# Output projection of a hybrid decoder layer: seven half-size products in place of eight

### What is the reference?

```python
        o_b = head_rmsnorm(o_b, hgrn_norm_w[l]) * jax.nn.silu(hg.astype(jnp.float32))

        mixed = jnp.concatenate([o_a, o_b], axis=-1).astype(x.dtype)
        x = x + mixed @ w_out[l]          # (512 x 2048) @ (2048 x 2048)
    return rmsnorm(x, final_norm_w)
```

### What does the change do?

The output projection becomes a scheme of the Strassen kind (seven products of half-size blocks). The inputs `mixed` are cut into halves of tokens and of features, the weights into halves of rows and of columns; sums and differences of the input blocks (`S1` to `S4`) are made by VectorE, those of the weight blocks by VectorE too: a block is loaded into one of two staging slots (`added`) and added in place to the piece that an earlier product used (`wslot`). Each product is made in two halves of 512 columns, so there are 14 steps of 4 pieces each, and a piece serves two token tiles, 12 matmuls. Steps 3, 4, 5, 7, 8, 9, 10 and 12 (counted from 0) need an addition for each of their 4 pieces. Results go to four pairs of banks and are added to or subtracted from one or two blocks of `y` by `take`; some products go on in a bank that holds an earlier one. Steps 6 to 13 also carry parts of the final norm. The two token tiles of the last step are run one after the other.

```diff
+OPERANDS = [("S1", 0), ("A11", 0), ("S3", 0), ("S2", 0), ("A11", 1), ("S3", 1), ("A12", 0), ("A22", 0), ("S4", 0),
+            ("A12", 1), ("S1", 1), ("S2", 1), ("S4", 1), ("A22", 1)]
+SUMS = [("S3", 0), ("S1", 0), ("S2", 0), ("S3", 1), ("S4", 0), ("S1", 1), ("S2", 1), ("S4", 1)]
+PRODUCTS = [("Z", "A11"), ("W", "A12"), ("X", "A11"), ("Y", "S1"), ("X", "S2"), ("W", "A22"), ("Y", "S4"), ("X", "S3"),
+            ("Y", "S1"), ("Z", "S2"), ("W", "A22"), ("Y", "S4"), ("Z", "S3"), ("X", "A12")]
+ADDS_ON = (4, 6, 7, 9, 11, 12)
+TAKEN_FIRST = {4: 2, 5: 1, 6: 3, 7: 4, 8: 6, 9: 0, 10: 5, 11: 8, 12: 9, 13: 7}
+WEIGHTS = [[(1, 0, 0, False)], [(0, 1, 0, False)], [(0, 0, 0, False)], [(0, 0, 1, True)], [(0, 1, 1, True)],
+           [(0, 1, 0, True)], [(0, 1, 1, False)], [(0, 0, 1, True)], [(1, 0, 0, False), (1, 0, 1, True)],
+           [(1, 1, 1, True)], [(1, 1, 0, True)], [(1, 1, 1, False)], [(1, 0, 1, True)], [(1, 1, 0, False)]]
+TAKES = [[(0, 2, 1)], [(0, 0, 1)], [(0, 0, 1)], [(1, 1, 1)], [(0, 1, -1)], [(1, 0, 1)], [(0, 1, 1)],
+         [(1, 0, 1), (1, 1, -1)], [(1, 3, 1)], [(0, 3, -1)], [(1, 2, 1)], [(0, 3, 1)], [(1, 2, 1), (1, 3, -1)], [(0, 2, 1)]]
+NPROD = len(PRODUCTS)
+QP = 4
+NF = NPROD * QP
...
+        def wslot(q):
+            return raw[:, q, :, :] if q < RAW else feat[:, 8 + 2 * (q - RAW):10 + 2 * (q - RAW), :]
+        def added(g):
+            return feat[:, 12 + 2 * (g % 2):14 + 2 * (g % 2), :]
...
+            def load(idx, q):
+                if WEIGHTS[idx][0][3]:
+                    g = adds_before(idx, q)
+                    if g >= 2:
+                        sp.wait_ge(add_ok, g - 1)
+                    sp.dma_start(added(g), block_rows(WEIGHTS[idx][0], q)).then_inc(add_in[g % 2], 16)
+                else:
+                    if idx == 1 and q >= RAW:
+                        sp.wait_ge(op_lo, op_count("S4", 0))
+                    else:
+                        sp.wait_ge(lo_ok, F_N + ((idx - 1) * QP + q if idx > 1 else q + RAW) + 1)
+                    sp.dma_start(wslot(q), block_rows(WEIGHTS[idx][0], q)).then_inc(chain_in[q], 16)
+                    if len(WEIGHTS[idx]) > 1:
+                        g = adds_before(idx, q)
+                        sp.wait_ge(add_ok, g - 1)
+                        sp.dma_start(added(g), block_rows(WEIGHTS[idx][1], q)).then_inc(add_in[g % 2], 16)
...
+            sp.wait_ge(op_lo, op_count("A22", 1))
+            for q in range(RAW):
+                load(3, q)
+            for t in range(2, NT):
+                sp.dma_start(y[t], x[t * P:(t + 1) * P, :]).then_inc(x2_in[t], 16)
+                load(3, t)
+            for idx in range(4, NPROD):
+                for q in range(QP):
+                    load(idx, q)
...
-            group(G_F, True, before=lambda p: pe.wait_ge(mix_lo, PK * (p + 1)))
-            with pe.Fori(0, 2) as i:
-                group(i + (G_F + 1), True)
-            group(G_F + 3, True, pieces=range(HP))
-            by_tile(G_F + 3, range(HP, NP))
+            def out_piece(idx, q, halves=(0, 1)):
+                bank, name = PRODUCTS[idx]
+                for kk in range(PK):
+                    k = q * PK + kk
+                    for a in halves:
+                        hi, lo = stationary(name, k, a)
+                        for j, (left, right) in enumerate(((hi, w_hi[:, q, kk, :]), (hi, w_lo[:, q, kk, :]),
+                                                           (lo, w_hi[:, q, kk, :]))):
+                            mm = pe.matmul(banks[bank][a][:, :], left, right,
+                                           start=(k == 0 and j == 0 and idx not in ADDS_ON),
+                                           stop=(k == KT // 2 - 1 and j == 2), skip_group_check=True)
+                return mm
+            pe.wait_ge(norm_ok, 16)
+            for idx in range(NPROD):
+                name = PRODUCTS[idx][1]
+                if idx in (2, 3):
+                    for c in (2 * idx - 4, 2 * idx - 3):
+                        pe.wait_ge(free[c], G_F)
+                if idx in TAKEN_FIRST:
+                    pe.wait_ge(taken, TAKEN_FIRST[idx] + 1)
+                for q in range(QP):
+                    if q % 2 == 0:
+                        pe.wait_ge(op_lo, op_count(name, q // 2))
+                    pe.wait_ge(lo_ok, F_N + idx * QP + q + 1)
+                    if idx < NPROD - 1:
+                        out_piece(idx, q).then_inc(piece_done, 1)
+                    else:
+                        mm = out_piece(idx, q, (0,))
+            mm.then_inc(half_done, 1)
...
+            for q in range(QP):
+                mm = out_piece(NPROD - 1, q, (1,))
+            mm.then_inc(half_done, 1)
...
+            def out_split(f):
+                if f >= NF:
+                    return
+                idx, q = f // QP, f % QP
+                if idx == 0:
+                    act.wait_ge(raw_in[q % RAW], 16 * (F_N // RAW + q // RAW + 1))
+                else:
+                    if WEIGHTS[idx][-1][3]:
+                        act.wait_ge(add_ok, adds_before(idx, q) + 1)
+                    else:
+                        act.wait_ge(chain_in[q], loads_through(idx))
+                act.wait_ge(piece_done, F_N + f - SPL + 1)
+                src = raw[:, q % RAW, :, :] if idx == 0 else wslot(q)
+                act.activation(w_hi[:, q, :, :], src, ACT.Copy).then_inc(hi_ok, 1)
...
+            def out_split(f):
+                if f >= NF:
+                    return
+                idx, q = f // QP, f % QP
+                src = raw[:, q % RAW, :, :] if idx == 0 else wslot(q)
+                dve.wait_ge(hi_ok, F_N + f + 1)
+                dve.tensor_tensor(w_lo[:, q, :, :], src, w_hi[:, q, :, :], ALU.subtract).then_inc(lo_ok, 1)
...
+            def add(f):
+                idx, q = f // QP, f % QP
+                if idx >= NPROD or not WEIGHTS[idx][-1][3]:
+                    return
+                g = adds_before(idx, q)
+                dve.wait_ge(add_in[g % 2], 16 * (g // 2 + 1))
+                if idx == 8:
+                    dve.wait_ge(chain_in[q], loads_through(8))
+                if g >= QP:
+                    dve.wait_ge(add_ok, g - QP + 1)
+                dve.tensor_tensor(wslot(q), wslot(q), added(g), ALU.add).then_inc(add_ok, 1)
+            def take(idx):
+                def f():
+                    dve.wait_ge(piece_done, F_N + (idx + 1) * QP)
+                    if idx:
+                        dve.wait_ge(taken, idx)
+                    for half, quarter, sign in TAKES[idx]:
+                        for a in range(2):
+                            t = 2 * half + a
+                            if idx < 4 or idx in (5, 7):
+                                dve.wait_ge(x2_in[t], 16)
+                            o = y[t][:, quarter * GW:(quarter + 1) * GW]
+                            mm = dve.tensor_tensor(o, o, banks[PRODUCTS[idx][0]][a][:, :],
+                                                   ALU.add if sign > 0 else ALU.subtract)
+                    mm.then_inc(taken, 1)
+                return f
+            p0, p1, p2 = slice(0, D // 2), slice(D // 2, D), slice(D // 2 + GW, D)
+            pq = slice(D // 2, D // 2 + GW)
...
+            def weigh(t, cols, n):
                 def f():
                     dve.wait_ge(fn_in, 16)
-                    dve.wait_ge(y_sq, 12)
-                    step(dve.tensor_tensor(y[c][:, 0:3 * GW], y[c][:, 0:3 * GW], fnb[:, 0:3 * GW], ALU.mult))
+                    dve.wait_ge(yss, n)
+                    step(dve.tensor_tensor(y[t][:, cols], y[t][:, cols], fnb[:, cols], ALU.mult))
                 return f
-            for p in range(NP):
-                split(G_F + 3, p)
-                if 1 <= p <= NT:
-                    weigh(p - 1)()
-            for c in range(NT):
-                wait_bank(dve, G_F + 3, c)
-                residual(3)(c)
-                dve.wait_ge(yss, c + 1)
-                step(dve.tensor_reduce(rsum[:, c:c + 1], rs[:, 4 * c:4 * c + 4], mybir.AxisListType.X, ALU.add))
-                dve.sem_inc(ysum, 1)
-                step(dve.tensor_tensor(y[c][:, 3 * GW:], y[c][:, 3 * GW:], fnb[:, 3 * GW:], ALU.mult))
-                dve.wait_ge(yrt, c + 1)
-                step(dve.reciprocal(rsum[:, c:c + 1], rsum[:, c:c + 1]))
+            def pre(t, n):
+                def f():
+                    dve.wait_ge(yss, n)
+                    a = rs[:, 4 * t:4 * t + 1]
+                    if t < 2:
+                        step(dve.tensor_tensor(a, a, rs[:, 4 * t + 1:4 * t + 2], ALU.add))
+                    step(dve.tensor_scalar(rsum[:, t:t + 1], a, 1.0 / D, EPS, ALU.mult, ALU.add))
+                    dve.sem_inc(y_pre, 1)
+                return f
+            todo = {0: [low("A12", 1), summed("S1", 1)], 1: [low("S1", 1)], 2: [summed("S2", 1)], 3: [low("S2", 1)],
+                    4: [summed("S4", 1)], 5: [low("S4", 1)], 6: [low("A22", 1)],
+                    38: [pre(2, 3), pre(3, 4)],
```

(216 more changed lines are left out.)

2 lines of the change are left out of this document (1 added, 1 removed).

### What did one profiled run look like?

How to read it: one execution, slowest core, us unless ns; L and a number is a source line. 1 busy time by engine, 2 the same in 40 slices (tenths; PEclk the granted TensorE clock), 3 DMA queues, 4 the chain that set the end, 5 groups by cost and what they waited for, 6 DMA issues and landing times.

```text
span 939.5 us, 12245 instructions
## 1 busy us (share of the span) xinstructions
PE 925.7 (99%) x4529; PEld 769.5 (82%) x4529; DVE 471.7 (50%) x788; ACT 368.3 (39%) x526; POOL 15.0 (2%) x31
## 2 busy tenths in 40 slices
PE   7999999999999999999999999999999999999996
PEld 4887888888888888888888888888888888888885
DVE  6642532227374553733576877777854442232353
ACT  6521612224252624424334544646435342322314
POOL 6000000000000000000000000000000000000000
PEclk9999999999999999999999999999999999999998
DMA  7252243332223222223322222222232355332224
GB/s 273 55 152 68 68 114 110 90 90 67 71 87 90 68 74 82 67 68 111 93 88 68 68 68 68 67 73 61 68 90 68 108 210 198 102 100 89 89 68 179
DMA packets 43858, 89.90 MB, mean 96 GB/s; under 512 B 4709, under 2 KB 4745, under 8 KB 42665
## 3 DMA queue, kind: packets, MB, share of 16 engines
q1 hardware_dynamic: 41042, 87.05, 30.8%
q10 hardware_dynamic: 2776, 2.31, 0.8%
HBM read 85.16 MB, written 4.19 MB: 95 GB/s over the span
## 4 chain that ended last, share of the span: by engine, by line
PE 97%; DVE 1%; ACT 1%; DMA 1%; issue 0%; SPq 0%; DVEq 0%; ACTq 0%
PE main L322 84%; PE sc L367 6%; PE po L391 2%; PE st L378 1%; PE po L394 1%; DVE feat L922 1%; DMA feat<-in_x 1%; PE st L356 0%; PE st L458 0%; PE st L457 0%; PE sc L437 0%; DVE w_lo L768 0%; ACT feat L600 0%; PE po L403 0%; PE sc L403 0%; PE sc L404 0%
## 5 line engine op out<-in xcount | busy, mean ns | idle before, releaser
L768 DVE TENSOR_TENSOR w_lo<-raw,w_hi 128x1024 fp32r<-128x1024 f32 x144 | 176.4, 1226 | 293.0 <-ACT w_hi L519 292.6
L519 ACT ACTIVATE w_hi<-raw 128x1024 fp32r<-128x1024 f32 x144 | 152.2, 1057 | 350.2 <-PE main L322 312.0
L322 PE MATMUL main<-h_hi,w_hi 128*128 128x512 f32 x640 | 258.3, 404 | 0.0
L322 PE MATMUL main<-h_hi,w_lo 128*128 128x512 f32 x640 | 250.4, 391 | 0.0
L322 PE MATMUL main<-h_lo,w_hi 128*128 128x512 f32 x640 | 249.3, 390 | 0.0
L322 PE MATMUL main<-w_hi,h_hi 128*128 128x512 f32 x512 | 202.7, 396 | 0.7 <-DVE h_lo L929 0.7
L322 PE MATMUL main<-w_hi,h_lo 128*128 128x512 f32 x512 | 200.7, 392 | 0.0
L322 PE MATMUL main<-w_lo,h_hi 128*128 128x512 f32 x512 | 200.3, 391 | 0.0
L322 PEld LDWEIGHTS main<-h_hi,w_lo 128*128 128x128 f32 x640 | 120.1, 188 | 26.5
L322 PEld LDWEIGHTS main<-h_hi,w_hi 128*128 128x128 f32 x640 | 120.4, 188 | 22.6
L322 PEld LDWEIGHTS main<-h_lo,w_hi 128*128 128x128 f32 x640 | 120.6, 188 | 22.3
(11 more groups left out here) (162 smaller groups left out, 607.4 us busy)
## 6 DMA issues: line engine op xcount, KB each, us to landing
raw<-in_w_in SPq DMA_DIRECT2D x112, 512.0 KB, 3.7
raw<-in_w_out SPq DMA_DIRECT2D x32, 512.0 KB, 3.7
feat<-in_x SPq DMA_DIRECT2D x6, 1024.0 KB, 7.8
val<-in_x SPq DMA_DIRECT2D x2, 1024.0 KB, 8.4
feat<-in_final_norm_w SPq DMA_DIRECT2D x1, 1024.0 KB, 9.4
out_y<-val SPq DMA_DIRECT2D x2, 512.0 KB, 2.7
out_y<-val ACTq DMA_DIRECT2D x2, 512.0 KB, 3.8
out_y<-feat SPq DMA_DIRECT2D x2, 512.0 KB, 2.7
```

Source lines behind the costliest of these rows:

```text
L322: mm = pe.matmul(main[c][:, :], a, b, start=(k == 0 and j == 0), stop=(k == KT - 1 and j == 2))
L519: act.activation(w_hi[:, q % SPL, :, :], raw[:, q % RAW, :, :], ACT.Copy).then_inc(hi_ok, 1)
L768: dve.tensor_tensor(w_lo[:, q % SPL, :, :], raw[:, q % RAW, :, :], w_hi[:, q % SPL, :, :], ALU.subtract).then_inc(lo_ok, 1)
```

### How fast was the old version?

| stretch, us | TensorE busy | VectorE busy | ScalarE busy | granted clock | DMA GB/s |
|---|---|---|---|---|---|
| whole span | 925.7 | 471.7 | 368.3 | 0.995 | 96 |
| 780 to 840 | 60.0 | 16.1 | 14.7 | 1.00 | 117 |
| 840 to 900 | 60.0 | 20.3 | 17.5 | 1.00 | 96 |
| 900 to 920 | 20.0 | 11.1 | 5.6 | 1.00 | 27 |
| 920 to 939.5 | 11.5 | 7.4 | 6.5 | 0.86 | 216 |

### Faster or slower?

The kernel now needs 0.59% more time.

The changed kernel takes 945.54 us (median of 4 runs, 944.91 to 945.61) against 939.57 us: a ratio of 1.0059, 95% interval 1.0047 to 1.0071. It is 6.0 us slower. The execution profiled here took 944.91 us and has a span of 943.2 us. The profile of before shows an execution that is 1.7 us longer than its median (other executions of that kernel have a span of 937.8 us at 939.54 us); that lies ahead of the output projection, which starts at 757.2 us there and at 755.5 us here.

What follows compares the result with a forecast made beforehand. It took TensorE to set the output projection's time, if operands keep up: from 939.57 us, 21.8 us saved against 23 us of stalls and 2 to 3 us of late end, giving 943 us, range 935 to 950.

Steps and rivals of the forecast that it cites:

- The saving on TensorE: Output projection: 672 of 768 matmuls remain, so TensorE could finish 21.8 us sooner if its operands keep up.
- The loop at 3.6 us a piece: Pieces needing an addition: VectorE's addition, ScalarE's copy and VectorE's split take about 3.6 us, against 2.72 us of matmuls.
- The stalls: TensorE waiting for weight pieces: 7 us in products 3 to 5, 12 in 7 to 10, 4 in the last; sum 23.
- a late start: Products 3 to 5: their first staged block, 3.7 us of transfer, starts late; counted within that stretch's 7 us of stalls.
- The late end: Kernel end: VectorE and ScalarE finish two tiles while TensorE ends and reach the others late, 2 to 3 us more.

### Why was the prediction right?

It forecast 943 us, slower, in a range of 935 to 950; 945.54 us was measured.

**The main cause.** The seven products save 96 of 768 matmuls, 21.8 us of TensorE, and TensorE stalls give 20.9 us of it back. What sets the pace in these stalls is a loop: the weight additions were put in such an order that VectorE adds a piece, ScalarE copies the sum to its rounded part, and VectorE must wait for that copy before it can do anything else. One round takes 3.49 us where a piece feeds TensorE for 2.72 us. With the addition moved one piece further ahead, and nothing else changed, the kernel took 934.69 us instead of 945.54, about half of the stalls; the other half was then held by the loads of weight blocks into two slots (below). With the additions left out but for two columns it took 924.16 us. The rest of the loss, 6.3 us, lies at the end: the time from TensorE's last matmul to the end of the span grew from 8.4 to 14.7 us.

**The saving on TensorE, 21.8 us: right.** With the stalls removed (addition two pieces ahead, staged transfers cut to a quarter) the 672 matmuls took 152.6 us from first start to last, 0.2274 us each.

**The loop at 3.6 us a piece: right in kind, 3.49 us by measurement.** The sum had counted whole durations of 1.23 us; in the trace an operation on VectorE starts 1.14 us after the one ahead of it where nothing is waited for, so the tail of one lies under the next. The Trainium skill, "Perfetto Trace Analysis", section "Optimizing Scalar/DVE Operations", says that the write-acknowledgement half of an instruction's overhead overlaps with the next instruction; the trace agrees, by 0.08 us of 1.22.

**The stalls, 7 us in products 3 to 5, 12 in 7 to 10, 4 at the last, in sum 23: 20.9 measured.** Step 6 starts at 830.16 us, 9.3 us later than 24 pieces of 2.72 us from 755.54; step 11 at 893.37 us, 8.8 us more; the rest is 2.7 us. So the sum was right to 2 us, while its parts were off by 2.3, 3.2 and 1.3 us with different signs; that these partly cancel in the sum is luck. In the first stretch VectorE also waited 2.2 us for the first staged block, until 785.27 us, a late start that the forecast had named.

**The late end, 2 to 3 us: the step that was mis-sized; it measured 6.3 us.** The prediction had VectorE and ScalarE finishing two tiles while TensorE ends. They begin only when the last split is done and the product before is taken (924.1 us), with TensorE's last matmul at 928.5; each tile is another chain between the two engines of 4.35 us, and the last tile's addition comes at 935.36 us instead of 929. With these two finishes cut to 32 columns the kernel took 940.74 us, 4.8 us less. Of the other 1.5 us the trace of that run shows that tile 0 is still added late, at 927.76 us, so that tile 1 comes 2.15 us after the start of the last matmul. The end was put some 4 us too low and the stalls 2 us too high, and the two errors partly cancel: that the total of 943 us came within 2.5 us of the measured time is in part luck.

**What the prediction did not say: there was a second limit behind the first.** With the loop out of the way VectorE waited 14.5 us for staged blocks, and 10.7 us of stalls were left, 5.5 of them in the two steps around the first staged blocks; with the staged transfers cut to a quarter as well the kernel took 923.82 us. In the order of the change the same cut is worth only 2.6 us. VectorE's amount of work, the obvious suspect busy for 137 us of the projection where it had been for 60.5, is not a limit: the run of 923.82 us holds the same 136 us of it, beside 152.9 us of TensorE. Whether more slots, or loading the rows of `x` at another time than the first staged blocks, would have helped was not tried.

### What carries over to other kernels?

When matmuls are saved by work on other engines, work out the chain of one piece, not the busy sums: two engines that hand a piece back and forth in program order cost the sum of their steps (3.49 us here), although neither is busy for more than 2.4 us of it. Put an independent operation between a producer's instruction and the one that waits for the answer; here that is one index, worth 10.9 us. And look at the end of the kernel on its own: what is queued ahead of the last tile on the finishing engines adds to the time even when the last matmul comes no later.

### What did the runs show of the hardware?

- On VectorE two operations of 128x1024 float32 with nothing to wait for start 1.14 us apart though each is shown with 1.22 us; across the hand-off to ScalarE and back the whole duration counts (1.25 us from the start of the addition to that of the copy). The Trainium skill, "VectorE: DVE Perf Modes", section "The TRN2 errata — SBUF-src ops pay a fixed extra latency per instruction", gives (N + 151) / 0.96 ns for such an operation, by which an estimate for 1024 columns is 1224 ns; the trace agrees on the duration, and shows the shorter step besides.
- A 512 KB block of weights landed 3.9 us after its issue (median), 4.5 us with the addition two pieces ahead, where the stretch from 780 to 905 us moved 227 GB/s for 211. The traffic of the stretch alone does not set it: with the staged blocks cut, other 512 KB blocks of the same kind took 3.8 us at 117 GB/s in the changed kernel's order and 4.7 us at 127 GB/s with the addition two pieces ahead. The blocks of 128 KB landed after 2.4 us. A quarter of the bytes took over half of the time, so a chain of load, add, load in few slots is not shortened in proportion to its bytes.
- TensorE stalled up to 1.7 us at a time some 25 times, and its granted clock stayed at 1.00, the level of 2.4 GHz, in every window of the output projection up to 928.7 us.
